# Sixteen pairs of conditioning sums moved into the runs of seven products, and token half sums taken from a kept fp32 input, in a two-layer backbone step

**Profile.** The page is one execution under the profiler, slowest core; times in us unless marked ns, Lnnn a source line. Parts: engine busy times, 40 slices in busy tenths (PEclk is TensorE's granted clock), DMA queues, the critical chain, the costliest instruction groups (busy, mean ns, idle before and its releaser), DMA issues.

```text
span 2727.8 us, 47679 instructions
## 1 busy us (share of the span) xinstructions
PE 2645.3 (97%) x18100; PEld 2614.6 (96%) x18100; DVE 2049.0 (75%) x3900; ACT 1023.0 (38%) x1770; POOL 0.2 (0%) x4
## 2 busy tenths in 40 slices
PE   8999999899999999999999999998999999999997
PEld 8999999899999999999999999998989999999996
DVE  6888786755766888868689888876476568977677
ACT  5115334543222531534452251544242225235253
POOL 0000000000000000000000000000000000000000
PEclk9999999999999999999999999999999999999998
DMA  7443432211333233233223324222214322332321
GB/s 287 136 143 102 149 116 93 84 66 51 117 131 115 71 119 129 87 117 105 77 99 130 127 81 164 94 93 74 76 45 146 120 80 97 129 114 92 124 93 55
DMA packets 77793, 295.24 MB, mean 108 GB/s; under 512 B 25168, under 2 KB 31568, under 8 KB 54096
## 3 DMA queue, kind: packets, MB, share of 16 engines
q1 hardware_dynamic: 51552, 211.16, 22.2%
q10 hardware_dynamic: 26096, 82.16, 9.4%
HBM read 289.62 MB, written 6.82 MB: 109 GB/s over the span
## 4 chain that ended last, share of the span: by engine, by line
PE 87%; DVE 9%; issue 1%; ACT 1%; DMA 1%; SPq 0%; ACTq 0%; DVEq 0%
PE psum L682 8%; PE psum L687 8%; PE psum L686 8%; PE psum L485 6%; PE psum L488 6%; PE psum L487 5%; PE psum L530 3%; PE psum L533 3%; PE psum L534 3%; PE psum L945 3%; PE psum L948 3%; PE psum L947 3%; PE psum L710 2%; PE psum L712 2%; PE psum L713 2%; PE psum L780 2%
## 5 line engine op out<-in xcount | busy, mean ns | idle before, releaser
L1009 ACT ACTIVATE w_hi<-w_raw 128x2048 fp32r<-128x2048 f32 x110 | 210.2, 1911 | 369.6 <-PE psum L485 201.5
L485 PE MATMUL psum<-Hh,w_hi 128*128 128x320 f32 x1024 | 316.4, 309 | 0.0
L488 PE MATMUL psum<-Hh,w_lo 128*128 128x320 f32 x1024 | 316.2, 309 | 0.0
L487 PE MATMUL psum<-Hl,w_hi 128*128 128x320 f32 x1024 | 316.2, 309 | 0.0
L682 PE MATMUL psum<-Th,w_hi 128*128 128x320 f32 x896 | 280.1, 313 | 22.5 <-ACT snaps L1040 22.5
L1431 DVE TENSOR_TENSOR w_lo<-w_raw,w_hi 128x2048 fp32r<-128x2048 f32 x110 | 251.9, 2290 | 63.1 <-ACT w_hi L1009 62.2
L687 PE MATMUL psum<-Th,w_lo 128*128 128x320 f32 x896 | 279.5, 312 | 0.0
L686 PE MATMUL psum<-Tl,w_hi 128*128 128x320 f32 x896 | 279.1, 311 | 0.0
L1517 DVE CUSTOM_DVE_ANT_0 junk<-ada_w,csilu 128x1024 bf16<-128x1024 f32 x144 | 176.0, 1222 | 67.3 <-DVEq L2044 48.2
L1025 ACT ACTIVATE w_hi<-sums 128x512 fp32r<-128x512 f32 x224 | 140.0, 628 | 188.8 <-DVE acc L1519 84.0
L682 PE MATMUL psum<-Uh,w_hi 128*128 128x320 f32 x672 | 209.6, 312 | 0.0
(11 more groups left out here) (271 smaller groups left out, 7276.0 us busy)
## 6 DMA issues: line engine op xcount, KB each, us to landing
w_raw<-in_wstream SPq DMA_DIRECT2D x184, 1024.0 KB, 4.9
ada_w<-in_ada ACTq DMA_DIRECT2D x145, 512.0 KB, 3.6
first_w<-in_ada SPq DMA_DIRECT2D x9, 512.0 KB, 14.8
first_w<-in_ada_first SPq DMA_DIRECT2D x6, 512.0 KB, 8.6
gath<-in_rpb SPq DMA_DIRECT2D x128, 24.0 KB, 3.4
G<-gath ACTq DMA_DIRECT2D x4, 768.0 KB, 4.5
X<-in_xT SPq DMA_DIRECT2D x8, 320.0 KB, 15.2
yT<-X SPq DMA_DIRECT2D x16, 160.0 KB, 1.8
```

The source lines that it names most:

```text
L485: m1 = pe.matmul(out, wh, rh, start=(k == 0), stop=False)
L487: pe.matmul(out, wh, rl, start=False, stop=False)
L488: mm = pe.matmul(out, wl, rh, start=False, stop=(k == nk - 1))
L1009: act.activation(hi, w_raw[:, r, :, :], ACT.Copy).then_inc(s_whi, 1)
```

**Starting point.**

- median of 3 runs: 2728.87 us
- profiled execution, its own time: 2729.56 us
- its span: 2727.8 us
- mean granted TensorE clock: 0.987
- PE busy, share of the span: 97%
- DVE busy: 75%
- ACT busy: 38%
- DMA: 108 GB/s on average

**Task.**

```python
def _mods(cvec, w_ada, b_ada):
    m = jax.nn.silu(cvec) @ w_ada + b_ada
    return m.reshape(cvec.shape[0], 1, N_MOD, D_MODEL)
def _swiglu(u, w_up, w_down):
    a, g = jnp.split(u @ w_up, 2, axis=-1)
    return (jax.nn.silu(g) * a) @ w_down
def _ffn_sublayer(x, mods, i, w_up, w_down, ln_g, ln_b):
    y = _swiglu(_modulate(x, mods, i), w_up, w_down)
    return _post_norm(x, y, mods, i, 0.5, ln_g, ln_b)
```

**Change tried.** The pairs per trip of the down-projections become fewer, the pair behind group 1 goes, and pairs stand inside named tiles of the runs (RUN_PAIRS: for s and group, the tiles that carry one). Per layer five pairs go into the runs of s = 0 and three into those of s = 2, 16 in all.

```diff
-DOWN_PAIRS = {(0, 0): (2, 3), (0, 1): (3, 3), (2, 0): (2, 2), (2, 1): (1, 2)}
+DOWN_PAIRS = {(0, 0): (2, 1), (0, 1): (3, 1), (2, 0): (1, 1), (2, 1): (2, 1)}
+RUN_PAIRS = {(0, 1): (1, 3, 5), (0, 2): (1, 3), (2, 1): (2, 5), (2, 2): (2,)}
```

On ACT the runs are written out without the loop, and the two loads of a pair stand in two tiles:

```diff
+            def seven_products(at, prepare, load=None):
...
+                if load == 1:
+                    ada_chunk(1)
...
                 prepare(4)
+                if load == 0:
+                    ada_chunk(0)
                 product_done()
...
-                over(act, n, [(use, 4), (C["prod"], 14), (C["snap"], 8), (C["late"], 2), (C["add"], 4), (C["func"], 4),
-                              (C["hsum"], 4), (C["wsum"], 8), (C["wraw"], 16), (C["whi"], 2)], trip, act_met)
...
+                for e in range(size):
+                    load = 1 if e in pairs else 0 if e - 1 in pairs else None
+                    seven_products(e, round_operand if e < size - 1 else next_tile, load)
...
-                            if e == 0:
+                            if e == 2:
                                 ada_pair()
...
-                    if group == 1:
-                        ada_pair()
```

On DVE the pair stands behind the late gate sum, and the loop goes too:

```diff
                 dve.wait_ge(s_snap, C["snap"].at(-4))
                 mark(dve.tensor_tensor(snaps[:, 3, :], snaps[:, 3, :], snaps[:, 1, :], ALU.add), "late")
+                if pair is not None:
+                    pair()
                 if operands:
                     low_operand(4)
                     low_operand(5)
...
+                for e in range(size):
+                    seven_products(e, e < size - 1, next_pair if e in pairs else None)
...
-                                if (m, h) == (0, 0):
+                                if (m, h) == (1, 0):
                                     next_pair()
...
-                    if group == 1:
-                        next_pair()
```

The fp32 input of the second token half is kept in eight buffers, and `token_sums` reads it instead of its high and low parts; it has six instructions instead of ten:

```diff
-        u32 = at("u32", 35840, [P, 4, HT])
+        u32 = at("u32", 35840, [P, 8, HT])
+        u32_first = at("u32_first", 0, [P, 4, HT])
...
-                n1 = done(t1, h12, h11, ALU.subtract)
-                n3 = done(t3, h22, h12, ALU.subtract)
-                n1 = done(t1, t1, l12, ALU.add, n1)
-                n3 = done(t3, t3, l22, ALU.add, n3)
+                n1 = done(t1, u12, h11, ALU.subtract)
+                done(t3, u22, u12, ALU.subtract)
                 n1 = done(t1, t1, l11, ALU.subtract, n1)
-                n3 = done(t3, t3, l12, ALU.subtract, n3)
-                n2 = done(t2, t3, h11, ALU.add, n3)
-                n2 = done(t2, t2, l11, ALU.add, n2)
+                n2 = done(t2, u22, t1, ALU.subtract, n1)
                 n4 = done(t4, h21, t2, ALU.subtract, n2)
                 done(t4, t4, l21, ALU.add, n4)
```

More of the change, by code:

```diff
@@ L148, in build, with u32_of, u32_opening @@
         std = at("std", 33280, [P, 2, HT])
-        u32 = at("u32", 35840, [P, 4, HT])
+        u32 = at("u32", 35840, [P, 8, HT])
+        u32_first = at("u32_first", 0, [P, 4, HT])
+        def u32_of(h, k):
+            return u32[:, 2 * (k % 4) + k // 4 if h else k % 4, :]
+        def u32_opening(h, k):
+            return u32_of(1, k) if h else u32_first[:, k % 4, :]
         sq = at("sq", 40960, [P, 4, HT])
@@ L1080, in seven_products @@
                     act.wait_ge(s_hsum, C["hsum"].next())
-                    act.activation(Hh[:, at, h * HT:(h + 1) * HT].rearrange("p a n -> p (a n)"), hf[:, h, :], ACT.Copy)\
+                    act.activation(Hh[:, at, h * HT:(h + 1) * HT], hf[:, h, :], ACT.Copy)\
                         .then_inc(s_hhi, 1)
@@ L1085, in seven_products, with seven_run @@
                 use_no[0] += 2
-            def seven_run(size):
+            def seven_run(size, pairs):
                 other_operands()
-                def trip(i):
-                    for m in range(2):
-                        seven_products(bass.ds(i * 2 + m, 1), round_operand)
                 def next_tile(j):
@@ L1096, in next_tile @@
                         round_tile()
[L1098 to L1103 removed]
+                for e in range(size):
+                    load = 1 if e in pairs else 0 if e - 1 in pairs else None
+                    seven_products(e, round_operand if e < size - 1 else next_tile, load)
             def round_token_sums(k):
[L1106 to L1107 removed]
+                act.wait_ge(s_tsum, C["tsum"].next(6))
+                act.activation(token_split(Th, k), snaps[:, :, :], ACT.Copy).then_inc(s_thi, 1)
             def down_tiles(pairs):
@@ L1126, in ada_pair, with ada_chunk @@
                 for s in (1, 0):
[L1127 to L1132, removed]
+                    ada_chunk(s)
+            def ada_chunk(s):
+                c = C["ada"].at()
+                if not isinstance(c, int):
+                    c = act.snap(c)
+                act.wait_ge(s_adone, c)
+                load_ada(c + FIRST_ADA, s)
+                C["ada"].next()
             def squares(h):
@@ L1155, in finish @@
                     if (l, s) != (DEPTH - 1, 2):
-                        act.wait_ge(s_u, C["u"].at() + (h * KD + k - 3))
+                        act.wait_ge(s_u, C["u"].at() + (KD if h else k - 3))
                         for lo, hi, v in SEGS[h]:
-                            i = act.activation(u32[:, k % 4, lo - h * HT:hi - h * HT], X[:, k, lo:hi], ACT.Identity,
+                            i = act.activation(u32_of(h, k)[:, lo - h * HT:hi - h * HT], X[:, k, lo:hi], ACT.Identity,
                                                bias=lnm[:, v, 1, k:k + 1], scale=lnm[:, v, 0, k:k + 1])
@@ L1226, in first_input @@
                     act.wait_ge(s_first, first_mods_ready(h, k))
-                    if i >= 4:
-                        act.wait_ge(s_u, i - 3)
+                    if h == 0 and k >= 4:
+                        act.wait_ge(s_u, i - 7)
                     for lo, hi, v in SEGS[h]:
-                        q = act.activation(u32[:, i % 4, lo - h * HT:hi - h * HT], X[:, k, lo:hi],
+                        q = act.activation(u32_opening(h, k)[:, lo - h * HT:hi - h * HT], X[:, k, lo:hi],
                                            ACT.Identity, bias=mods[0][:, v, k:k + 1],
@@ L1234, in first_input @@
                     act.wait_ge(s_u32, i + 1)
-                    act.activation(Uh[:, k, h * HT:(h + 1) * HT], u32[:, i % 4, :], ACT.Copy).then_inc(s_fu, 1)
+                    act.activation(Uh[:, k, h * HT:(h + 1) * HT], u32_opening(h, k), ACT.Copy).then_inc(s_fu, 1)
                 act.dma_start(ccol[:, :, :], a["ccol"]).then_inc(s_ccol, 16)
@@ L1287, in ffn @@
                     else:
-                        seven_run(size)
+                        seven_run(size, RUN_PAIRS[s, group])
                     if group < 2:
@@ L1466, in token_sums @@
             def token_sums(k):
-                (h11, l11), (h12, l12), (h21, l21), (h22, l22) = [
-                    [x[:, k + 4 * half, h * HT:(h + 1) * HT].bitcast(F32) for x in (Uh, Ul)]
-                    for half in range(2) for h in range(2)]
+                h11, l11, h21, l21 = [x[:, k + k0, 0:HT].bitcast(F32) for k0 in (0, 4) for x in (Uh, Ul)]
+                u12, u22 = u32_of(1, k), u32_of(1, k + 4)
                 t1, t2, t3, t4 = [snaps[:, j, :] for j in range(4)]
@@ L1699, in hidden_low, with seven_products @@
             def hidden_low(at, h):
-                hh, hl = [t[:, at, h * HT:(h + 1) * HT].rearrange("p a n -> p (a n)") for t in (Hh, Hl)]
+                hh, hl = [t[:, at, h * HT:(h + 1) * HT] for t in (Hh, Hl)]
                 dve.wait_ge(s_hhi, C["hhi"].next())
                 mark(dve.tensor_tensor(hl, hf[:, h, :], hh.bitcast(F32), ALU.subtract), "h")
-            def seven_products(at, operands=True):
+            def seven_products(at, operands, pair):
                 y, z = bank(use_no[0], 1, 0, HT), bank(use_no[0] + 1, 0, 0, HT)
@@ L1735, in seven_products, with seven_run @@
                 C["prod"].next(7)
-            def seven_run(size):
+            def seven_run(size, pairs, next_pair):
                 for j in range(4, 7):
                     low_operand(j)
[L1741 to L1751, removed]
+                for e in range(size):
+                    seven_products(e, e < size - 1, next_pair if e in pairs else None)
             def first_up(chunks):
@@ L1887, in ffn @@
                     else:
-                        seven_run(size)
+                        seven_run(size, RUN_PAIRS[s, group], next_pair)
                     if group == 0:
```

15 lines of the change are left out of this document (8 added, 7 removed).

**After the run.** Run time went up by 1.0%.

The changed kernel takes 2756.42 us (median of four runs, 2754.11 to 2762.98) beside 2729.07 us for the kernel before (four runs, 2728.73 to 2729.53): 1.0104 times the time, 95% interval 1.0086 to 1.0122. The profiled execution is the longest of the four, 2762.98 us; what sets it apart from the others is told further down.

What follows compares the result with a forecast made beforehand. PE, busy 97% of the span, was taken to bound the kernel, with its waits and half clock. Against 2729.56 us, -36.8 + 49.6 + 21.8 = +34.6; forecast 2764 us, own range 2750 to 2777, 8 in 10 for 2730 to 2784.

Steps and rivals of the forecast that it cites:

- entries, waits and clock: Entries of the runs: PE's 22.5 us of waits for ACT's copy and 10.5 us of half clock go, 33.0 us gained.
- first feed-forward and the rest: First feed-forward: moved pair in `up` and shorter token sums remove a 2.1 us wait and 1.7 of half clock, 3.8 us.
- sixteen holes: Runs: each moved pair delays ACT's copy of group 0, so PE waits 3.1 us before group 2; 16 make 49.6 us.
- clock behind them: Half clock behind four in five of the new holes, 1.36 us a hole, 21.8 us in all, bounds 0 and 27.
- No pile-up: One tile after a pair DVE has caught up (245.86 against the copy's end at 245.87), so every pair pays its hole alone.
- Rival (c): Runs: the delay piles up as DVE needs over one tile to recover, 4.4 us a pair, 2784 us; 5%.
- Rival (d): Entries of the runs keep their holes despite the change, 2764 + 33 = 2797 us; 4%.
- (e): Runs: holes of about 2.3 us without loss of clock balance the gain, no difference, 2729 us; 5%.
- rival (a): Runs: the holes come but the clock stays up, +12.8, 2742 us; 14%.
- Hidden loads, issues and loops: Loads issued from ACT's queue, SP's later refill of `w_raw` and the loops' vanished register instructions: priced at zero.
- Rival (b): Runs: the moved sums are hidden in DVE's idle time, about 2 us a tile, kernel faster at 2692 us; 14%.
- The token sums: Token sums fall from 160 to 96 DVE instructions, about 27 us of DVE; price zero, up to 0.4 us a sum if exposed.

Runs made afterwards that it cites:

- others_only: The changed kernel with all 16 pairs back in the down-projections and behind group 1, the rest of the change kept: 2722.99 us, 0.9982 of before.
- short_sums: The changed kernel with each reduction of a moved pair made over 64 of the 1024 products, the rest of those sums left out: 2689.81 us.
- two executions: The changed kernel without an edit, profiled twice: 2762.98 us in the first execution, 2753.98 us in the second.
- half_pairs: The changed kernel with the second chunk's reductions and the copy into `mods` one tile later: 2702.44 us, 0.9906 of before.
- single_sums: The changed kernel with each pair in a run cut into four single reductions, spread over two tiles: 2700.95 us, 0.9899 of before.
- single_late_load: The kernel of single_sums with the loads of ada_w moved later in the tile, behind ACT's roundings of group 4: 2689.82 us, 0.9862 of before.
- up_move: The kernel before with only the pair in `up` moved from the first tile to the second, long token sums kept: 2732.96 us, 1.0018 of before.

**Why the prediction was right, point by point.**

The terms of the sum, in us, with what the runs give for each:

| term | predicted | measured | from |
|---|---|---|---|
| entries, waits and clock | -33.0 | -33.2 | others_only less short_sums |
| first feed-forward and the rest | -3.8 | -4.9 | before less others_only |
| sixteen holes | +49.6 | +46.2 | 16 x 2.89, timeline after |
| clock behind them | +21.8 | +20.4 | what is left: 2756.42 - 2689.81 - 46.2 |

The measured terms make +28.5. They must come near the whole, for they are differences of the same times and the last one is what is left; a count of its own for the clock follows below. The medians differ by 27.35; the 1.1 left is the difference between the kernel before beside the changed one (2729.07) and beside others_only (2727.93). Each term is off by less than 4 us, all in one direction: 6.1 of the 7.6 us by which the forecast was too high. The rest is that difference of 1.1 and rounding (the forecast's own sum for the median is 2763.5). Its range, from its own bounds, would end at 2772 us and not at 2777; the measured time lies inside either.

**The entries** were read rightly: the one pair left in the second trip lets PE in without a wait, and the two long stretches at half clock went with the holes.

**The hole** came in its place and with its cause, ACT's copy behind a rounding that waits for DVE. Its size was 0.2 us too large, 2.89 in place of 3.1. The pair is 5.27 us as predicted, and the step that was mis-sized is the spare time of the chain. The forecast came from 5.27 added to 3.1 late, so 2.2 taken up; measured are 2.4. From the end of the late sum to PE's start the forecast added up 240.0 - 230.99 = 9.01 us; measured are 231.77 - 223.00 = 8.77. DVE gives 0.17 of the 0.24 (the pair begins 0.08 before the late sum ends, and the value sum takes 0.51 where 0.60 was read from the earlier trace rows), ACT's roundings and copy 0.07.

**No pile-up** was worked out to within 0.01 us, and it was that close where the clock stayed up. Behind the hole at 427.34 (clock 1.00), one tile on, in DVE's timeline and then ACT's:

```profile
435.87 0.48 DVE L1720 TENSOR_TENSOR hf<-snaps,psum 128x320 f32<-128x320 f32 x1
436.43 0.49 DVE L1722 TENSOR_TENSOR snaps<-snaps 128x320 f32<-128x320 f32 x1
...
435.96 0.44 ACT L1053 ACTIVATE snaps<-psum 128x320 f32<-128x320 f32 x1 [1.13 <-PE psum L700]
```

The value sum ends at 436.35, the copy for the late sum at 436.40: DVE has caught up with 0.05 us to spare. Rival (c) falls, by the equal length of all sixteen holes and by the time. Rival (d) falls with the empty windows at the entries, (e) with the time.

**The clock**: four in five was the guess from five holes; 13 of 16 and 10 of 16 were counted in two executions. So rival (a), holes without a loss of clock, is refuted, while 20.4 us belongs to the median and is no constant: against 2689.81 + 46.2, the first execution lost 27 and the second 18. The clock's own record agrees: beyond the 40.6 us of short_sums they have 57.9 and 37.9 us at half clock, and half of that is 29 and 19. About 1.6 us of the 20.4 is something else, the second matmul behind each hole, which starts 0.25 us after the first instead of 0.15 even where the clock stays at 1.00. The Trainium skill, page TensorE: Matmul & The Clock Gate, section on HAM oscillation, would give no loss for pauses of this kind. The 23 falls behind 32 holes of 2.7 us stand against it; that the holes of 0.2 to 0.3 us in half_pairs brought none agrees with it.

**Hidden loads, issues and loops** were costed at nothing, and short_sums, which has them all, shows that at this place they cost nothing. In single_sums the issue in front of the copy did cost, because the wait in front of it then ended late; the forecast had named that place and the 0.9 us that it could spare. Rival (b), hidden sums, was wrong for this change, but its time, 2692 us, is nearly that of single_late_load: the runs do have the room for these sums, in pieces.

**The token sums** at a price of zero held for the changed kernel; up_move shows what they are worth beside the pair in its new place: with the long ones the move loses 5.0 us, with the short ones (others_only) the kernel gains 4.9. The forecast gave the gain to both edits together and did not see that the move alone loses. In rival (c) the pair's 5.15 us stands in no row (the earlier trace rows gives 5.27); nothing rests on it.

**What to carry to other kernels.**

An engine's free time in a period tells only how much work can be added, not how much in one place; for that, follow the chain from the insertion to the engine that must not stop, and put in no more than its spare time at once. A hole of 2.7 us cost 2.9 us of waiting and, at the median, 1.3 us on top, nearly all of it clock, so many equal small holes can outweigh a few long ones. When an engine executes in written order, look at what stands behind each of its waits: here a copy whose input had been ready for nearly 4 us stood behind a rounding, and later behind the issue of a load.

**What was not expected of the hardware.**

The same kernel with the same sixteen holes, of 2.72 to 2.73 us each, spent 98.5 us at half clock in one execution and 78.5 in another, and the times differ by 9.0 us. Which of the holes is followed by a fall is not the same in the two (the fourth, near 398, is in the first and is not in the second), though in both no fall stands behind the fifth. The spread of the changed kernel's times, 8.9 us against 0.8 for the kernel before beside it, fits this; what decides over a single hole was not tried and stays open.
